# Other order of the first products of a Strassen pass and of the x tiles ahead of it

### Which function is being tuned?

```python
for layer in range(DEPTH):
    g = norm_gains[layer]
    h = h + 0.5 * swiglu(rmsnorm(h, g[0]), ffn_w_gate[layer, 0], ffn_w_up[layer, 0], ffn_w_down[layer, 0])
    u = rmsnorm(h, g[1])
    mix = even_mixer(...) if layer % 2 == 0 else odd_mixer(...)
    h = h + mix
    h = h + 0.5 * swiglu(rmsnorm(h, g[2]), ffn_w_gate[layer, 1], ffn_w_up[layer, 1], ffn_w_down[layer, 1])
return rmsnorm(h, final_norm)[:, N_META:]
```

### Which lines change?

In the first group of each pass ("leads") TensorE's order of products is another, p5 starts its own bank in place of adding to a copy of u, and VectorE subtracts u there instead. The slots of s1 and s3 are exchanged for that group. T1 gets its high and low part together with B11, ScalarE writes -T1 into the place of T2, and the weight sums stand between the steps of the x tiles. The sum of squares is one float32 product per half, the root is taken after it for both halves, and root and reciprocal stand ahead of a11 and s3 of the second group. The std tiles lose the wide form with its split eviction. The order of forms in memory is another.

```diff
-B11, B12, B21, B22, T1, T3, T2, T4 = range(8)
+B11, B12, T1, B21, B22, T3, T2, T4 = range(8)
+def leads(g):
+    return g == GROUP[PASS_OF[g]][0]
 # TensorE, first group of a pass
                         p1(n, real, new)
+                        p5(n, real, new)
                         p1(n + 1, real, new)
+                        p5(n + 1, real, new)
+                        p2(n, real, new)
+                        p2(n + 1, real, new)
+                        if q and not p:
+                            pair_sums(V_FFN[q], real)
                         p7(n, real, new)
                         p6(n, real, new)
-                        if q and not p:
-                            pe.wait_ge(acc_free, tiles_before(TILE[down_name(q, p)], 3))
-                            sums(V_FFN[q], 3, real)
-                        p2(n, real)
-                        p5(n, real)
-                        if q and not p:
-                            pe.wait_ge(root_ready, V_FFN[q] + 1)
-                        p7(n + 1, real)
-                        p3(n, real)
-                        p6(n + 1, real)
-                        p4(n, real)
-                        p2(n + 1, real)
-                        p5(n + 1, real)
+                        p7(n + 1, real, new)
+                        p6(n + 1, real, new)
+                        p4(n, real, new)
+                        p3(n, real, new)
+                        p3(n + 1, real, new)
+                        p4(n + 1, real, new)
                         continue
 # p7
+                if leads(g) and PASS_OF[g][1] == 0 and PASS_OF[g][0]:
+                    pe.wait_ge(root_ready, V_FFN[PASS_OF[g][0]] + 1)
+            def pair_sums(v, real):
+                ...
+                for h in range(2):
+                    last = pe.matmul(psum[:, 4 * h + 3, 0:w], ones[:, :], ss[:, lo + w * h:lo + w * (h + 1)], start=True, stop=True)
+                last.then_inc(stat_done, 1)
 # std tiles
-                from_x(c, c, 0, first=c == 0, between=first_sums if c == 2 else None, wide=True, both=xs0)
+                from_x(c, c, 0, first=c == 0, between=first_sums if c == 2 else None, both=xs0)
 # ScalarE, forms of x
-            def first_form(v, m, real):
-                act.activation(fh[:, 0, m, 0:width(real)], halves(x[:, m, :], real)[:, 0, :], ACT.Copy,
-                               scale=gain(v, m)).then_inc(fh_ready, 1)
+            def first_forms(q, j, real):
+                w = width(real)
+                act.wait_ge(t1_ready, 4 * q + j + 1)
+                act.activation(fh[:, 0:2, j, 0:w], ff[:, B11:T1 + 1:2, j, 0:w], ACT.Copy).then_inc(first_high, 1)
+                act.activation(ff[:, T2, j, 0:w], ff[:, T1, j, 0:w], ACT.Copy, scale=-1.0).then_inc(t1_negative, 1)
 # ScalarE, first group of a pass
+                    if g == first:
+                        p1_copy(2 * g + 1, real)
+                        if (q, p) == (0, 0):
+                            high_s4(g)
+                        high_a22(g)
+                        if q and not p:
+                            pair_root(V_FFN[q], real)
+                            warm(ACT.Silu)
+                        high_a11(g + 1)
 # VectorE, first group of a pass
+                    if g == first:
+                        if (q, p) == (0, 0):
+                            low_s4(g)
+                        low_a22(g)
+                        if q and not p:
+                            norm(V_FFN[q], real)
+                        low_a11(g + 1)
+                        sum_s3(g + 1)
+                        c22(2 * g, real)
+                        c22(2 * g + 1, real)
+                        c21(2 * g, real)
+                        low_s3(g + 1)
+                        gate_a_out(g, real)
+                        sum_s1(g + 1)
+                        sum_s2(g + 1)
+                        c21(2 * g + 1, real)
+                        gate_b_scale(g, real)
+                        continue
 # VectorE, c22 of the first group
+                if leads(g):
+                    ...
+                    dve.tensor_tensor(bank, bank, u, ALU.subtract).then_inc(u_added, 1)
 # VectorE, out_tiles (down is changed alike)
                 for i, m in enumerate(ORDER):
-                    if i == 4:
-                        sum_s1(g)
-                        sum_s2(g)
-                        low_s3(g)
-                    if i == 6:
-                        sum_s4(g)
                     dve.wait_ge(chunk_done, n + i + 1)
                     residual(m, acc_slot(t + i), real).then_inc(acc_free, 1)
                     if i < 4:
                         next_low(n + i)
-                    x_tile(q, i, real)
-                    if i == 3:
+                    if i == 4:
+                        sum_s1(g)
+                    if i == 5:
+                        sum_s2(g)
+                    if i == 6:
+                        low_s1(g)
+                    if i == 7:
+                        sum_s4(g)
+                    x_sums(q, i, real)
+                    if i == 2:
                         low_a11(g)
+                    if i == 4:
                         sum_s3(g)
-                    if i == 4:
+                    if i == 6:
                         low_s2(g)
-                    if i == 5:
-                        low_s1(g)
-                    if i == 6:
-                        low_s4(g)
-                low_a22(g)
-                low_sum(v)
+                    if i == 7:
+                        low_s3(g)
+                    x_low(q, i, real)
+                low_s4(g)
```

More of the change, by code:

```diff
@@ L42 @@
 ORDER = (0, 4, 1, 5, 2, 6, 3, 7)
-B11, B12, B21, B22, T1, T3, T2, T4 = range(8)
+B11, B12, T1, B21, B22, T3, T2, T4 = range(8)
+HIGH_AT = {B11: 0, T1: 1, B22: 2, T3: 3, T2: 4, T4: 5}
 SPLIT = {0: 0, 1: 1, 4: 2}
 V_FFN = (0, 2, 3, 5)
+PASS_OF_V = {v: q for q, v in enumerate(V_FFN)}
 RING_STAGES = (("ffn0s", 2 * STD_F, 2 * STD_F), ("ffn0a", 16, KT), ("ffn0b", 16, KT), ("ev_in", EV_TILES, EV_TILES),
@@ L80, in raw_slot, with leading, ring_place @@
     return (CHUNK[down_name(*PASS_OF[g])] + QUARTERS.index(kind)) % RING
-def form_slot(kind, g):
-    if kind in RING_FORMS:
-        return (CHUNK[down_name(*PASS_OF[g])] + RING_FORMS.index(kind)) % RING
-    return 4 if kind == "a11" else 5
+def leads(g):
+    return g == GROUP[PASS_OF[g]][0]
+def leading(g):
+    return sum(leads(h) for h in range(g + 1))
+def ring_place(kind, g):
+    return RING_FORMS.index("s1" if leads(g) and kind == "s3" else kind)
+def form_slot(kind, g):
+    if kind == "a11":
+        return 4
+    if kind == ("s1" if leads(g) else "s3"):
+        return 5
+    return (CHUNK[down_name(*PASS_OF[g])] + ring_place(kind, g)) % RING
 RAW_COUNT, RAW_BEFORE = {}, {}
@@ L661, in groups @@
                         high_s1(g)
-                    p1_copy(2 * g, real)
+                        p1_copy(2 * g, real)
+                    if g == first:
[7 more added lines that the diff above has]
+                        high_a11(g + 1)
                     if g > first:
                         hidden_high(g - 1, real, 0)
[L665 to L668, removed]
+                        u_copy(2 * g, real)
                         high_s4(g)
@@ L673, in groups @@
                     u_negative(2 * g, real)
-                    if g == first and q and not p:
-                        act.wait_ge(root_ready, V_FFN[q] + 1)
-                    p1_copy(2 * g + 1, real)
+                    if g > first:
+                        p1_copy(2 * g + 1, real)
+                    if g > first and g + 1 < end:
+                        high_a11(g + 1)
                     if g + 1 < end:
-                        high_a11(g + 1)
                         high_s3(g + 1)
-                    u_copy(2 * g + 1, real)
                     if g > first:
+                        u_copy(2 * g + 1, real)
                         act.wait_ge(hl_ready, FT * q + group_f(g))
@@ L714, in down @@
                 last = (q, p) == (3, 1)
+                x_next = p and not ring_next and not last
                 g = None if ring_next or last else GROUP[(q, 1) if p == 0 else (q + 1, 0)][0]
                 if last:
-                    act.wait_ge(ones_set, 1)
-                    act.activation(root_warm[:, :], ones[:, 0:1], ACT.Sqrt).then_inc(table_warm, 1)
+                    warm(ACT.Sqrt)
                 for i in range(KT):
-                    if ring_next or i < 6:
+                    if i < 6:
                         next_high(n + 2 * i)
[L722 to L727, removed]
+                    elif ring_next:
+                        next_high(n + 2 * i)
+                    if x_next and i == 7:
+                        warm(ACT.Sqrt)
                     if not real:
@@ L731, in down @@
                         act.activation(spare[:, 2, 0:BACK], back(i % 4, 1), ACT.Copy).then_inc(down_back, 1)
-                    if p and not last:
+                    if i < 6 or ring_next:
```

(220 more changed lines are left out.)

243 lines of the change are left out of this document (133 added, 110 removed).

### What does the profiler show before the change?

The page is one execution under the profiler, slowest core; times in us unless marked ns, Lnnn a source line. Parts: engine busy times, 40 slices in busy tenths (PEclk is TensorE's granted clock), DMA queues, the critical chain, the costliest instruction groups (busy, mean ns, idle before and its releaser), DMA issues.

```text
span 1893.1 us, 31889 instructions
## 1 busy us (share of the span) xinstructions
PE 1834.6 (97%) x13095; PEld 1726.3 (91%) x13095; DVE 1356.6 (72%) x1798; ACT 868.6 (46%) x1368; POOL 53.2 (3%) x68
## 2 busy tenths in 40 slices
PE   8799999999998999999989999999999989999997
PEld 8799999999998999999979999998998879889986
DVE  7866876657777866886778678766656778668855
ACT  6443554334445543554455435544423455435542
POOL 0000000000000000000000000000123000000000
PEclk9899999999999999999999999999999999999999
DMA  7123223331222233223222323233212123333231
GB/s 187 69 87 114 90 92 103 118 122 66 68 68 73 95 95 106 90 101 101 78 78 101 98 93 101 93 114 115 79 67 68 67 68 101 97 104 101 94 113 61
DMA packets 81495, 176.81 MB, mean 93 GB/s; under 512 B 7172, under 2 KB 12580, under 8 KB 81352
## 3 DMA queue, kind: packets, MB, share of 16 engines
q1 hardware_dynamic: 80936, 174.49, 28.8%
q10 hardware_dynamic: 416, 0.29, 0.0%
HBM read 171.35 MB, written 3.41 MB: 92 GB/s over the span
## 4 chain that ended last, share of the span: by engine, by line
PE 85%; DVE 9%; ACT 3%; issue 2%; DMA 0%; SPq 0%; DVEq 0%; ACTq 0%
PE psum L1771 18%; PE psum L1830 12%; PE psum L1832 12%; PE psum L1833 12%; PE psum L1872 8%; PE psum L1781 6%; PE psum L1779 3%; PE psum L1780 3%; PE psum L1784 3%; PE psum L1783 3%; DVE rms L1196 1%; DVE wl L1062 1%; ACT fh L596 1%; DVE fl L1178 1%; ACT wh L534 1%
## 5 line engine op out<-in xcount | busy, mean ns | idle before, releaser
L1830 PE MATMUL psum<-fh,wh 128*128 128x264 f32 (+1 forms) x2016 | 590.3, 293 | 35.8 <-DVE fl L1162 19.9
L1832 PE MATMUL psum<-fl,wh 128*128 128x264 f32 (+1 forms) x2016 | 573.3, 284 | 0.0
L1833 PE MATMUL psum<-fh,wl 128*128 128x264 f32 (+1 forms) x2016 | 573.0, 284 | 0.0
L1830 PEld LDWEIGHTS psum<-fh,wh 128*128 128x128 f32 x2016 | 382.7, 190 | 41.9 <-DVE fl L1162 21.0
L1832 PEld LDWEIGHTS psum<-fl,wh 128*128 128x128 f32 x2016 | 382.2, 190 | 2.7
L1833 PEld LDWEIGHTS psum<-fh,wl 128*128 128x128 f32 x2016 | 382.1, 190 | 0.0
L1062 DVE TENSOR_TENSOR wl<-raw,wh 128x1024 fp32r<-128x1024 f32 x189 | 233.2, 1240 | 152.4 <-ACT wh L534 152.3
L534 ACT ACTIVATE wh<-raw 128x1024 fp32r<-128x1024 f32 x190 | 199.5, 1055 | 273.7 <-PE psum L1771 160.2
L1771 PE MATMUL psum<-xs,wh 128*128 128x264 f32 (+1 forms) x1120 | 204.5, 301 | 4.6 <-DVE xs L1149 3.4
L1781 PE MATMUL psum<-hs,wh 128*128 128x512 f32 x528 | 208.3, 395 | 0.0
L1771 PE MATMUL psum<-hs,wh 128*128 128x512 f32 (+2 forms) x760 | 192.5, 349 | 0.8 <-DVE hs L1281 0.8
(11 more groups left out here) (303 smaller groups left out, 2861.0 us busy)
## 6 DMA issues: line engine op xcount, KB each, us to landing
raw<-in_w_gate_up SPq DMA_DIRECT2D x175, 512.0 KB, 3.6
raw<-in_w_down SPq DMA_DIRECT2D x64, 384.0 KB, 3.2
raw<-in_w_down SPq DMA_DIRECT2D x64, 320.0 KB, 2.9
raw<-in_od_in SPq DMA_DIRECT2D x21, 512.0 KB, 3.5
raw<-in_ev_in SPq DMA_DIRECT2D x18, 512.0 KB, 3.5
raw<-in_ev_out SPq DMA_DIRECT2D x8, 512.0 KB, 3.5
raw<-in_od_out SPq DMA_DIRECT2D x8, 512.0 KB, 3.4
x<-in_x_t SPq DMA_DIRECT2D x8, 264.0 KB, 5.0
```

Of the source, the lines that this page charges most:

```text
L1830: pe.matmul(psum[:, bank, 0:w], wh[:, slot, cols], high_x, start=start and j == 0, stop=False, skip_group_check=True)
L1832: pe.matmul(psum[:, bank, 0:w], wh[:, slot, cols], low_x, start=False, stop=False, skip_group_check=True)
L1833: last = pe.matmul(psum[:, bank, 0:w], wl[:, slot, cols], high_x, start=False, stop=j == 3, skip_group_check=True)
```

### How long did it take before?

| | |
|---|---|
| median of 3 runs | 1895.7 us (1893.13 to 1896.35) |
| the profiled execution | 1894.9 us, span 1893.1 us, mean granted clock 0.989 |
| PE (matmul) busy | 1834.6 us, 97% |
| DVE (VectorE) busy | 1356.6 us, 72% |
| ACT (ScalarE) busy | 868.6 us, 46% |
| chain that ended last | PE 85%, DVE 9%, ACT 3%, issue 2% |

### What was predicted before the run?

The prediction took TensorE to bound the kernel, with 35 us of waits at four block starts: some 24 us back, 5 more from the clock, minus 5 for new waits and extra matmuls, 24 us less: 1872 us, range 1862 to 1884.

### Faster or slower?

Faster: a run takes 1.5% less time than it did.

The changed kernel takes 1866.1 us (median of four runs, 1864.6 to 1866.5) against 1895.3 us for the kernel before on the same chip: ratio 0.985, 95% interval 0.983 to 0.986. That is 29.1 us less. The forecast was 1872 us, 1862 to 1884.

The account below looks back on a forecast made before the run.

Parts of the forecast that it names:

- Holes at the block starts, filled by p5 and p2: Starts of the four feed-forward blocks: TensorE's 35 us of waits for forms of x filled by early products, some 24 back.
- Evictions sooner because weight work moves behind them: Block starts: three VectorE passes on s4 and s3 move behind the last residual, which VectorE reaches about 3.5 us sooner.
- The start of ffn0: First of four block starts counted in the 35 us; first stage: matmuls cost about 1.5 us, VectorE loses 7 of split evictions.
- The sum: Whole kernel: some 24 of 35 us back, clock 5 more, minus 5 for new waits and extra matmuls: 24 us less.
- Root, reciprocal, extra matmuls: Costs: p7's root wait about 1.3 us at three starts, c22 0 to 2 per start, matmuls about 1.5; 5 us together.
- c22 behind the reciprocal: Block starts: the 3.46 us reciprocal stands ahead of c22, on which p3 waits, worth 0 to 2 us per start.
- The clock: Behind the waits at block starts the granted clock drops, perhaps 8 us over four starts; 5 us counted as gain.
- The feared other side: Reordered ScalarE and VectorE queues delay all eight pass starts by 4 to 5 us each, about 1903 us; slower given 0.04.

### Why was the prediction right, and where its steps missed?

**The main cause.** The kernel became 29.1 us faster (1895.3 to 1866.1) because TensorE hardly stands still any more at the starts of ffn1, ffn2 and ffn3. Its waits there fell from 24.3 to 6.2 us, and the granted clock of the 24 us at each start rose from 0.93, 0.86 and 0.86 to 1.00. Read by pairing the evictions of the same group in the traces of both kernels, these gave 6.65, 10.1 and 7.6 us, 24.4 us together. Two parts of the change make it, and each is needed: the new order of TensorE's first products, and the work on the weights moved out of the way of the evictions of x. With p5 and p2 alone held until the last forms of x are written, as in effect before, the kernel took 1883.1 us, 17.0 us more. With only VectorE's and ScalarE's weight work put back in clumps ahead of the evictions it took 1885.5 us, 19.3 us more. With both undone it took 1900.4 us, 34.3 us more, and TensorE waited 24.5 us for forms of x at these starts (23.6 us in the kernel before, none in the changed one). Together these prices are more than the 24.4 us, and so not shares of it: other parts of the change cost time at these starts, and the clock was lower too.

**Holes at the block starts, filled by p5 and p2: right for three of four.** The forecast had the new order fill 35 us of waits and some 24 of them come back. At ffn1 to ffn3 TensorE's waits fell from 24.3 us to 6.2 us (3.0 for the root, 3.3 for the copy of p1). That p1 and p5 need only the first four tiles, and that two p5 and two p2 cover what the two p1 did not, is what the trace shows: at ffn2 the last forms are ready 7.5 us behind the first p1, and the two p1, two p5 and two p2 last 9.4 us (measured at ffn1; the forecast had 9.8).

**Evictions sooner because weight work moves behind them: right in kind, too small.** The forecast had VectorE reach the last x tile about 3.5 us sooner, by three passes. At ffn2 the last addition to x now begins 1.5 us behind TensorE's first p1 in place of 8.5, at ffn1 0.2 us (571.01 less 570.81) in place of 6.1 (577.99 less 571.85). Besides the passes that were moved behind it, the weight sums no longer stand in a row ahead of the eviction before it, of x tile 3, whose forms every p1 and p5 needs: its low part is complete 2.4 us ahead of the first p1 at ffn2, in place of 2.9 us behind it. The forecast priced only the last tile, and for the kernel with the weight work in clumps I expected 2 to 8 us, where 19.3 were measured.

**The start of ffn0: the step that failed.** The sum had the holes of all four starts closing, 11.4 of the 35 us of them at ffn0, with VectorE relieved by some 7 us of split evictions there. The start of ffn0 gave 0.9 us, with one hole of 8.1 us in place of two of 3.8 and 7.7, and it begins 1.5 us later (59.38 against 57.91 us), as the forecast had it for the extra matmuls. VectorE's time was saved, but stood idle: it waited 3.7 and 1.2 us for the first weights with the second-half forms of x queued behind them, and its last form came at 78.4 us, against 73.2 before. With the forms of two k tiles put into that wait the kernel took 1860.3 us, 5.8 us less; with the bank that TensorE waited for freed some 9 us earlier instead it took 1867.3 us, nothing gained, as the hole only moved to p2, which waits for ScalarE's copy of p1 behind the last of the tiles made without Strassen.

**The mixers: not in the forecast.** About 5 us came ahead of the two mixers, where the down tiles before them are now evicted between the two weight chunks. With both chunks ahead again the kernel took 1869.1 us, 3.0 us more. The forecast had looked at the waits of the Strassen products alone; the wait of TensorE for the low parts of x at the odd mixer (2.54 us, clock 0.86 there) was in the trace of the kernel before. With both chunks ahead the wait came back and the clock stayed at 1.00, so the other 2 us go with the lower clock of the kernel before; why it fell there stays open.

**Root, reciprocal, extra matmuls: right in size, one wait missed.** The forecast gave 5 us for all. The root costs 1.0 us at each of three starts, with its table load done ahead (the load is 1.28 us in the rows), and the extra matmuls 1.5 us. For c22 behind the reciprocal TensorE never waited. What the forecast did not have are the waits put down to the copy of p1, 1.0 to 1.2 us at ffn1 to ffn3 and 6.6 us over all eight passes. The Trainium skill gives about 1283 ns for the load in "ScalarE: Activation LUTs", What ACT_TABLE_LOAD costs; the rows agree on the load.

**The clock: right in sign.** The forecast had 5 us more for it; TensorE's busy time fell by 8.2 us, and the mean granted clock went from 0.989 to 0.996. Before and further on behind the hole of 8.1 us at ffn0 the matmuls of 264 columns follow each other in 0.12 us, and right behind it in 0.22 (clock of the 24 us there 0.86): the upper of the clock's two levels (2.4 GHz), and the lower (1.2 GHz). The Trainium skill ("TensorE: Matmul & The Clock Gate", What's actually happening) has the array's clock pass fewer pulses after idleness; this trace agrees.

**The feared other side** (queues that hold up p5, c22 or the next sums at all eight pass starts, 1903 us) did not come: the second passes lose at most some 0.6 us each.

**The total.** That it came within 6 us is in part luck: the start of ffn0 gave hardly anything of the 11.4 us of holes that the sum counted on in part, and the mixers gave about 5 us that it did not have.

### What carries over to other kernels?

Where a queue feeds TensorE at the border of two stages, fill from both sides: give TensorE first what needs the fewest of the late inputs, and take out of the feeder's in-order queue, ahead of each eviction, whatever is not needed before it. Look for every input that gates the first work and not only the last one: here the forms of the last but one x tile cost 9.4 us of waits with the weight work in clumps, and those of the last one 10.6 us with p5 and p2 held back. Before you free what an engine waits for, ask when the next thing that it needs arrives; a hole of 8 us became one of 10 elsewhere and the time stayed.

### What was not expected of the hardware?

A hole cost more than its length. With p5 and p2 held until the last forms of x were written, three holes of together 10.6 us took 15.9 us, read by pairing the evictions of the same group in both traces; with the weight work in clumps 13.0 us took 21.6. The clock of the 24 us at each start was 0.93 and 0.86 in these two kernels, against 1.00 without the holes. Such a hole is worth about one and a half times its idle time here. Yet a wait of 2.54 us at the odd mixer went with a clock of 0.86 in one kernel and of 1.00 in another, so the price isn't read from the length of one wait alone.
